# Block 1 of a two-block network: selection cut into pieces, forget logarithms moved, bias rows on ScalarE, branch sums a pair behind, modulation products spread

## The chip, the cores and the metric

The kernel runs on one core of one Trainium2 chip. The metric is device time in microseconds (us) of one execution, as the median of several runs. PE is TensorE, ACT is ScalarE, DVE is VectorE, POOL is GpSimd and SP is SyncE, which issues the weight transfers.

## The reference, cut to what matters

Two blocks run one after the other on 256 tokens of width 1024, two layers each. The change is in block 1 alone. One of its layers is:

```
mod = c @ mod_w[l] + mod_b[l]                      # 6 vectors of 1024: sh1, sc1, g1, sh2, sc2, g2
h = rmsnorm(x) * (1 + sc1) + sh1
q_a,k_a,v_a,q_i,k_i,w_i,q_f,k_f,v_f,f_f,gates = split(h @ w_in[l])
score = sum_h w_i[h] * relu(q_i[h] @ k_i.T / 8)    # selection: keep the 64 best keys of each query
o_a = softmax(q_a @ k_a.T / 8 over the kept keys) @ v_a          # "sparse", 8 heads
cum = cumsum(log_sigmoid(f_f + forget_bias))       # forget logarithms, summed over tokens
o_b = softmax(q_f @ k_f.T / 8 + cum[q] - cum[k], causal) @ v_f   # "fox", 8 heads
x = x + g1 * ((sigmoid(gates_a) * (o_a @ w_branch_a) + sigmoid(gates_b) * (o_b @ w_branch_b)) @ w_out)
h = rmsnorm(x) * (1 + sc2) + sh2
x = x + g2 * (conv_ffn(h, w_up, conv_w, conv_b) @ w_down)
```

Everything is float32.

## The kernel before, in words

**Data and products.** Activations lie feature-major (128 features by 256 tokens). Every float32 matrix product is made of three fp32r products, high by high, high by low and low by high. A weight block is 128x1024 (eight 128x128 pieces). SP brings blocks in pairs, as chunks of 1 MB, into a ring of 5 (`ring`); ACT copies a block to its high part (`w_hi`, L1562) and DVE subtracts to get the low part (`w_lo`, L1894), up to six blocks ahead of PE (`SPLIT`). A feature tile of `h @ W` is 24 matmuls of 256 columns on PE (`linear`, L1254, lines L1269, L1270, L1275).

**Order.** `plan` (L178) writes down one list of steps. Each engine walks the same list and carries out its part of each step in that order, waiting on semaphores; so the list fixes the order on every engine. Ahead of its part of a step, an engine splits the weight blocks that the step allows (`split_to`). PSUM has 7 banks, handed out in turn (`n_bank % 7`), so a step waits until the user seven banks earlier has been read out, and one bank (`sums`) for column sums and for the attention output.

**The attention stage of a layer.** Token-major products make v, the small columns and the rotated q and k. `idx` scores the keys: PE, then relu on ACT, then weighted sums on DVE. `cum` turns the forget logarithms into prefix sums: DVE writes four copies `lf32` (L2069), PE multiplies by a triangle (L1381 to L1383). `decay2` (L2077) makes from the sums, on DVE, the rows `rhs32` and the eight row sets `lhs32` that a fourth matmul adds to every fox logit (L1410). Then come four fox q tiles, four fox k tiles (`qkf`), and the selection `topk` (L2116): per query tile t, eight rounds of an 8-wide maximum and a replacement on DVE, then the mask. `att` writes four logit steps (`lg`, two heads each, one bank each, L1407 to L1412 on PE, masked on DVE at L2153) and the exponentials on ACT; `att_out` writes transposes (`tp`, L1421), their copies to SBUF (even ones on DVE, odd ones on ACT), the products with v (`pv`, L1439) and the division (`no`, L2182). Between these steps `gate()` puts the 16 gate tiles (24 dense matmuls each), whose tanh goes to `sig`.

The calls are, for fox with query tile 0 and 1 (f0, f1) and sparse (s0, s1), in this order: logits f0, logits f1, output f0, logits s0, output f1, turn f0 (`ot`), logits s1, output s0, turn f1, output s1, turn s0, a gate, turn s1, a gate. The two `topk` steps stand ahead of all this, one between the q and the k tiles, one behind the k tiles.

**Behind the attention.** `y1` makes, per j of 8, the two branch tiles, gated sums on DVE, and their high part `m_hi` on ACT (L1720) and low part `m_lo` on DVE (L2207); `wo1` multiplies by w_out, the first three tiles as one group. The norm is `stat` (squares on ACT), `root` (sums on PE, L1331 and L1334; root on ACT and DVE) and `norm` (h and its halves). The feed-forward has 22 `up` steps of two tiles and 8 `dn` tiles of 22 pieces.

**Modulation.** `mod` vectors are made in 40 parts behind a start that makes two of the six for layer 0: a part is one 1 MB chunk from the ring, 16 small matmuls on PE (L1350) and a copy on ACT (`modacc`, L1609). After four parts `modred` (L1354) sums them with one-column matmuls (L1362). A queue in fixed order is emptied by `some_mod()`: three times early in the attention, after every second gate, once in `y1`, in `up` only for what the layer itself still needs, and after every `dn` tile of layer 0.

Of the kernel before, what the change touches and what calls it, by code (L numbers as in the profile page):

```python
# [44 lines left out]
KF = FF // P  # L45
TOPK = 64
CHUNK = 64
OQ, OK_, OV = 0, 512, 576
# [129 lines left out]
def plan():  # L178
# [99 lines left out]

    def norm(kind, after, src, i=None, rooted=False, **more):

        if i is None:
            i = stats(after, src)
        if not rooted:
            root(i, kind)
        hn = p.count("h_norm") if kind in ("mod", "gain", "mem", "mem2") else None
        p.add("norm", mode=kind, i=i, hn=hn, src=src, **more)


# [30 lines left out]
    for l in range(L1):  # L319
        norm("mod", None, "x", x_stats, rooted=l == 0, l=l, which=0,  # L320
             early=shifted if l == 0 else None)
# [29 lines left out]
        def bias(h):  # L351
            if l == 0:
                p.add("bias", hp=h, ps=p.full_bank())
# [6 lines left out]
        for q in range(2):  # L360
            ev2 += pair("tm", qa[2 * q:2 * q + 2], what="qa", q=q)
            bias(1 + q)
        p.add("rope", grp=1, after=ev2, l=l)
        turned_i = [p.add("tr", grp=0, j=j, n=min(2, 5 - j), ps=p.full_bank(), l=l).ps for j in (0, 2, 4)]
# [10 lines left out]
        bcum = p.full_bank()  # L375
        p.add("cum", ps=bcum, l=l)
        p.add("decay2", l=l, ps=bcum, turned=turned_a)
        idx(1)
        qf = plain("w_in", l, OQF, 4)
        qk = [fm("qkf", qf[j], what="q", j=j, l=l).ps for j in range(4)]  # L380
        p.add("topk", t=0, l=l, W=P)
        some_mod()
        kf = plain("w_in", l, OKF, 4)
        qk += [fm("qkf", kf[j], what="k", j=j, l=l).ps for j in range(4)]
        p.add("topk", t=1, l=l, W=2 * P)
        gates = []
        gi = iter(range(16))

        def gate():
            j = next(gi, None)  # L390
            if j is None:
                return
            if j % 2 == 0:
                gates.extend(plain("w_in", l, OG + P * j, 2))
            fm("gate1", gates[j], j=j, l=l)
            if j % 2:
                some_mod()
# [495 lines left out]
def program(nc, weights, small, const, levels, buckets, far, x_t, mem_t, pos, scratch, out):  # L893
    p = schedule()
    ctx = ExitStack()
    with ctx:
# [159 lines left out]
        f_log = sem("f_log_done")  # L1056
        decay_ready = sem("decay_ready")
        bias32 = sem("bias32_ready")
        qk_hi = sem("fox_qk_hi_done")
# [490 lines left out]
        def _(act):  # L1550
# [102 lines left out]
            def decay(st):  # L1653
# [26 lines left out]
            def gate1(st):  # L1680
                wait_ready(act, st.ps)
                if st.j == 7:
                    act.wait_ge(mask_ready, 2 * (st.l + 1))
                act.activation(sig[:, st.j, :], bank[st.ps.bank][:, 0:S], ACT.Tanh,
                               scale=0.5).then_inc(taken[st.ps.bank], 1)
# [22 lines left out]
            def ot(st):  # L1708
                wait_ready(act, st.ps)
                n = st.H // 2  # L1710
                if st.H == 4:
# [6 lines left out]
                               ACT.Copy).then_inc(o_hi, 1)  # L1718

            def y1(st):  # L1720
# [137 lines left out]
            def hgn(st):  # L1858
# [4 lines left out]

            do = dict(setup=setup, bias=bias, mod=mod, stat=stat, root=root, norm=norm, tm=tm, decay=decay, idx=idx, tr=tr,
                      qkf=qkf, gate1=gate1,
                      ex=ex, tp=tp, ot=ot, y1=y1, up=up, upend=upend, load_bias=load_bias, p2=p2, cb=cb, hf=hf, z=z,
                      zend=zend, gate2=gate2, br=br, m2end=m2end, wo2=wo2, lnsum=lnsum, lnend=lnend, hgf=hgf, hgscan=hgscan,
# [11 lines left out]
        def _(ve):  # L1879
# [188 lines left out]

            def cum(st):  # L2069
                ve.wait_ge(f_log, st.l + 1)  # L2070
                for r in range(4):
                    m = ve.scalar_tensor_tensor(lf32[:, :, r, :], fx[:], 0.0, fln[:], ALU.min, ALU.subtract)
                    if r < 3:
                        own.inc(m)
                m.then_inc(decay_ready, 1)

            def decay2(st):  # L2077
                wait_ready(ve, st.ps)
                for u in st.turned:
                    wait_ready(ve, u)  # L2080
                f = bank[st.ps.bank][0:32, 0:S]
                s0, l0, low = CO["sel_rhs"][0], CO["sel_lhs"][0], CO["sel_lo"][0]
                step(ve.tensor_copy(cum_h[:], f))
                step(ve.scalar_tensor_tensor(cum_x[:], cum_h[:].bitcast(F32), co[0:32, low:low + 1], f, ALU.mult, ALU.add))
                own.inc(ve.tensor_scalar(rhs32[:], cum_x[:], co[0:32, s0:s0 + 1], co[0:32, s0 + 1:s0 + 2], ALU.mult,
                                         ALU.add))
                for h in range(8):
                    m = ve.tensor_scalar(lhs32[:, h, :], cum_x[:], co[0:32, l0 + h:l0 + h + 1],
                                         co[0:32, l0 + 8 + h:l0 + 9 + h], ALU.mult, ALU.add)
                    if h < 7:  # L2090
                        own.inc(m)
                m.then_inc(taken[st.ps.bank], 1)
                wait_taken(ve, st.ps)
                ve.sem_inc(bias32, 1)

# [20 lines left out]
            def topk(st):  # L2116
# [3 lines left out]
                work, gt, eq = selw[:, 0, 0:W], selw[:, 1, 0:W], selw[:, 2, 0:W]  # L2120
                ve.wait_ge(scored, (2 * st.l + t + 1) * 8)

                step(ve.memset(score[0:CHUNK, t, W - CHUNK:W], NEG))
                for r in range(TOPK // 8):
                    step(ve.max(top8[:], sc if r == 0 else work))
                    if r < TOPK // 8 - 1:
                        step(ve.match_replace(work, top8[:], sc if r == 0 else work, -3e38))
                own.inc(ve.tensor_scalar(gt, sc, top8[:, 7:8], 0.0, ALU.is_gt, ALU.add, accum_out=tcnt[:, 0:1]))
# [83 lines left out]
            def y1(st):  # L2212
# [12 lines left out]
            def wo1(st):  # L2225
                if st.j == 0:
                    m_low(st.l, KD - 1)
                wait_ready(ve, st.ps)
# [247 lines left out]
            def m2end(st):  # L2476
# [3 lines left out]
                      rope=rope, decay=decay,  # L2480
                      cum=cum, decay2=decay2, qkf=qkf,
                      idx=idx, topk=topk, lg=lg, ex=ex, tp=tp, no=no, ot=ot, y1=y1, wo1=wo1, dn=dn, up=up, upend=upend,
# [76 lines left out]
```

## Time and profile before

| | |
|---|---|
| median of 3 runs | 1663.98 us (1662.65 to 1668.76) |
| the profiled execution | 1672.67 us, of which 1670.9 us is the span from the first to the last instruction |
| mean granted TensorE clock | 0.961 of full |
| PE busy | 1568.5 us (94%) |
| DVE, ACT busy | 1149.1 us (69%), 821.1 us (49%) |

Block 1 ends at about 970 us of the span. Layer 0's attention stage lies between about 35 and 234 us, its branch and output tiles to 285, its feed-forward to 504; layer 1's attention stage between 517 and 700, its feed-forward behind 756. The granted clock has two levels in this trace, 1.00 (2.4 GHz) and 0.50 (1.2 GHz); a stretch that shows a value between has part of each.

### The profile page before, as it was taken

The numbers are of one execution on the slowest core, as the hardware profiler recorded it, in microseconds if no ns is written. First come the engines' busy times: TensorE is split into PE (matmuls) and PEld (weight loads), VectorE is DVE, ScalarE is ACT, GpSimd is POOL, SyncE is SP. The second block draws the span as 40 slices with busy tenths as digits, with TensorE's granted clock in tenths as the row PEclk, the third lists the DMA queues.
The fourth block names the chain that finished last, engine by engine and source line by source line (L and its number), as shares of the span: only waits on it lengthen the run. The fifth ranks groups of instructions, "written<-read, shape, count | busy, mean of one in ns | idle before, by whom it ended". The sixth has DMA issues, their size and how long they took to land. (4 is left out here: it accounts for less than half of the span.)

```text
span 1670.9 us, 31558 instructions
## 1 busy us (share of the span) xinstructions
PE 1568.5 (94%) x12768; PEld 1495.0 (89%) x12768; DVE 1149.1 (69%) x2178; ACT 821.1 (49%) x1493; POOL 57.4 (3%) x60
## 2 busy tenths in 40 slices
PE   5989998999998899999999989999999798999997
PEld 4878998999987888998999988899999788998997
DVE  5665456788535674467887676977877659777874
ACT  3533544565434434445555554464445654644453
POOL 1000001000000000010000110000000100000000
PEclk8987999999998989999999999999999999999999
DMA  9642455465564444454655543253345432543430
GB/s 396 248 151 111 194 194 185 152 228 202 190 265 167 163 176 173 182 202 145 228 208 184 193 172 134 102 194 134 127 177 177 152 126 102 183 146 129 175 127 25
DMA packets 42047, 288.87 MB, mean 173 GB/s; under 512 B 4624, under 2 KB 6672, under 8 KB 7472
## 3 DMA queue, kind: packets, MB, share of 16 engines
q1 hardware_dynamic: 38880, 280.83, 45.2%
q10 hardware_dynamic: 3024, 6.03, 1.0%
q8 instruction: 102, 1.67, 0.4%
q14 instruction: 41, 0.34, 0.1%
HBM read 284.75 MB, written 2.10 MB: 172 GB/s over the span
## 5 line engine op out<-in xcount | busy, mean ns | idle before, releaser
L1894 DVE TENSOR_TENSOR w_lo<-ring,w_hi 128x1024 fp32r<-128x1024 f32 x436 | 526.6, 1229 | 314.7 <-ACT w_hi L1562 313.4
L1269 PE MATMUL bank<-h_hi,w_hi 128*128 128x256 f32 x2256 | 642.1, 292 | 11.3 <-ACT h_hi L1627 7.4
L1270 PE MATMUL bank<-h_hi,w_lo 128*128 128x256 f32 x2256 | 631.8, 287 | 0.0
L1275 PE MATMUL bank<-h_lo,w_hi 128*128 128x256 f32 x2256 | 583.7, 287 | 0.0
L1562 ACT ACTIVATE w_hi<-ring 128x1024 fp32r<-128x1024 f32 x436 | 447.5, 1052 | 94.6 <-PE bank L1275 93.7
L1269 PEld LDWEIGHTS bank<-h_hi,w_hi 128*128 128x128 f32 x2256 | 443.1, 196 | 23.8 <-issue 20.3
L1270 PEld LDWEIGHTS bank<-h_hi,w_lo 128*128 128x128 f32 x2256 | 443.5, 197 | 0.5 <-issue 0.5
L1275 PEld LDWEIGHTS bank<-h_lo,w_hi 128*128 128x128 f32 x2256 | 414.2, 196 | 0.2
L1269 PE MATMUL bank<-a_hi,w_hi 128*128 128x256 f32 x352 | 99.8, 284 | 0.0
L1270 PE MATMUL bank<-a_hi,w_lo 128*128 128x256 f32 x352 | 98.7, 280 | 0.0
L1275 PE MATMUL bank<-a_lo,w_hi 128*128 128x256 f32 x352 | 98.6, 280 | 0.0
L1307 PE MATMUL bank<-w_hi,h_hi 128*128 128x256 f32 (+1 forms) x304 | 88.4, 294 | 5.5 <-ACT h_hi L1627 4.6
L1308 PE MATMUL bank<-w_lo,h_hi 128*128 128x256 f32 (+1 forms) x304 | 87.3, 291 | 0.0
L1269 PE MATMUL bank<-y_hi,w_hi 128*128 128x256 f32 x304 | 83.6, 281 | 0.0
L1270 PE MATMUL bank<-y_hi,w_lo 128*128 128x256 f32 x304 | 82.9, 279 | 0.0
L1313 PE MATMUL bank<-w_hi,h_lo 128*128 128x256 f32 (+1 forms) x304 | 82.5, 289 | 0.0
L1275 PE MATMUL bank<-y_lo,w_hi 128*128 128x256 f32 x304 | 78.9, 281 | 0.0
L1738 ACT ACTIVATE conv_a<-bank,sm 128x256 f32<-128x256 f32 x44 | 24.8, 564 | 104.7 <-PE bank L1275 104.7
L1350 PE MATMUL bank<-ring,c_wide 128*32 128x256 f32 x736 | 52.2, 405 | 19.8 <-DMA ring<-weights 19.8
L1269 PEld LDWEIGHTS bank<-a_hi,w_hi 128*128 128x128 f32 x352 | 66.7, 189 | 3.3 <-issue 3.3
L1307 PEld LDWEIGHTS bank<-w_hi,h_hi 128*128 128x128 f32 x304 | 61.0, 201 | 8.9 <-issue 7.6
L1270 PEld LDWEIGHTS bank<-a_hi,w_lo 128*128 128x128 f32 x352 | 66.6, 189 | 0.0
(334 smaller groups left out, 2407.2 us busy)
## 6 DMA issues: line engine op xcount, KB each, us to landing
ring<-weights SPq DMA_DIRECT2D x266, 1024.0 KB, 4.9
pos_bias<-scratch ACTq DMA_DIRECT2D x4, 512.0 KB, 5.9
x<-x_t ACTq DMA_DIRECT2D x1, 1024.0 KB, 6.1
scratch<-line ACTq DMA_DIRECT2D x1, 1024.0 KB, 8.8
mem_x<-mem_t ACTq DMA_DIRECT2D x1, 1024.0 KB, 6.4
out_t<-x SPq DMA_DIRECT2D x2, 512.0 KB, 2.7
co<-const SPq DMA_DIRECT2D x1, 462.0 KB, 6.5
levels_f<-levels ACTq DMA_DIRECT2D x1, 448.0 KB, 11.2
```

The source lines that it names most:

```text
L1269: pe.matmul(to, WH[:, b % SPLIT, o, :], hi[:, k, :], start=(i == 0), stop=False)
L1270: pe.matmul(to, WL[:, b % SPLIT, o, :], hi[:, k, :], start=False, stop=False)
L1275: last = pe.matmul(to, WH[:, b % SPLIT, o, :], lo[:, k, :], start=False, stop=(i == n - 1))
L1307: pe.matmul(o, q, WH[:, s:s + m.n, k, :], start=(k == 0), stop=False)
L1308: pe.matmul(o, q, WL[:, s:s + m.n, k, :], start=False, stop=False)
L1313: last = pe.matmul(o, q, WH[:, s:s + m.n, k, :], start=False, stop=(k == KD - 1))
L1350: m = pe.matmul(to[q:q + 32, 0:256], cpad[:, k, :], w[:, k, :], start=(k < 4), stop=(k >= 4), tile_position=(0, q))
L1562: act.activation(WH[:, b % SPLIT], ring_half(b), ACT.Copy).then_inc(w_hi, 1)
L1738: act.activation(to[:, st.j % 3, :], bank[u.bank][:, 0:S], ACT.Identity, scale=ss(("conv_w", st.l, 2), c), bias=ss(("conv_b", st.l), c)).t ...
L1894: ve.tensor_tensor(WL[:, b % SPLIT], ring_half(b), WH[:, b % SPLIT].bitcast(F32), ALU.subtract).then_inc(w_lo_v, 1)
```

## The change

- The selection of a query tile is five pieces instead of one step: four with two rounds each, one with the mask. Each of the first pieces stands behind a gate (`choosing`): two in the f0 logits, two in the f1 logits, one in the f0 output (this completes tile 0), two in the f1 output. Of the last three for tile 1, one stands behind the f1 output, two behind the turn of f0; the s1 logits follow.
- Six gates instead of four stand in the fox logits (behind three of each four logit steps), two instead of three in each fox output.
- The four copies of the forget logarithms (`lf`) are made on DVE ahead of the second rotation, and `idx(1)` stands ahead of `decay2`. The eight row sets `lhs32` are made by ACT, and DVE frees the bank of the prefix sums before that.
- In `y1` ACT makes the high part of a pair one pair later, DVE the low part two pairs later.
- A modulation part stands before and one behind the `norm` step of three norms (layer 1's first, both layers' second) if the queue isn't empty. `up` empties the queue at every odd j, so layer 0 there takes 11 parts instead of 4; `dn` keeps one per tile. Layer 1's gates and `y1` take none any more.

```diff
+    def gap_mod():
+        if queue and not state["summed"]:
+            mod(*queue.pop(0))
+
+    def norm(kind, after, src, i=None, rooted=False, mods=False, **more):
...
         if not rooted:
             root(i, kind)
+        if mods:
+            gap_mod()
         hn = p.count("h_norm") if kind in ("mod", "gain", "mem", "mem2") else None
         p.add("norm", mode=kind, i=i, hn=hn, src=src, **more)
+        if mods:
+            gap_mod()
...
+        p.add("lf", l=l)
         p.add("rope", grp=1, after=ev2, l=l)
...
         p.add("cum", ps=bcum, l=l)
+        idx(1)
         p.add("decay2", l=l, ps=bcum, turned=turned_a)
-        idx(1)
...
-            if j % 2:
+            if j % 2 and queue and queue[0] > (0,9,9) and len(queue) > 4 or j % 2 and l == 0:
                 some_mod()
-        f0 = att("fox", l, 0, 8, P, 0, qk, v_taken, [gate, None, gate, None])
-        f1 = att("fox", l, 1, 8, 2 * P, 1, qk, v_taken, [gate, None, gate, None])
-        att_out(f0, [gate, gate, gate])
+
+        def choosing():
+            gate()
+            choose()
+        f0 = att("fox", l, 0, 8, P, 0, qk, v_taken, [choosing, gate, choosing, None])
+        f1 = att("fox", l, 1, 8, 2 * P, 1, qk, v_taken, [choosing, gate, choosing, None])
+        att_out(f0, [choosing, gate])
         s0 = att("sparse", l, 0, 8, P, 0, turned_a, ev[:2])
-        att_out(f1, [gate, gate, gate])
+        att_out(f1, [choosing, choosing])
+        choose()
         ots = [att_turn(f0, 4)]
+        choose(len(chosen))
         s1 = att("sparse", l, 1, 8, 2 * P, 1, turned_a, ev[:2])
...
-        norm("mod", None, "x", made, l=l, which=1)
+        norm("mod", None, "x", made, l=l, which=1, mods=True)
...
-            if j % 4 == 2 and queue and queue[0][0] == l:
+            if j % 2 and queue:
                 some_mod()
...
+            def decay2(st):                                  # on ACT
+                act.wait_ge(bias_rows, st.l + 1)
+                l0 = CO["sel_lhs"][0]
+                for h in range(8):
+                    m = act.activation(lhs32[:, h, :], cum_x[:], ACT.Identity, scale=co[0:32, l0 + h:l0 + h + 1],
+                                       bias=co[0:32, l0 + 8 + h:l0 + 9 + h])
+                m.then_inc(bias32, 1)
...
             def y1(st):                                      # on ACT
-                if st.br:
-                    act.wait_ge(y_sum, st.n + 1)
-                    act.activation(MH[:, st.j, :], ysum[:, 4 + st.j % 2, :], ACT.Copy, scale=0.5).then_inc(m_hi, 1)
+                if st.br and st.j:
+                    m_high(st.l, st.j - 1)
...
+                if st.part == 0:
+                    ve.wait_ge(scored, (2 * st.l + t + 1) * 8)
+                    step(ve.memset(score[0:CHUNK, t, W - CHUNK:W], NEG))
+                if st.part < TOP_PARTS:
+                    for r in range(st.part * TOP_ROUNDS, (st.part + 1) * TOP_ROUNDS):
+                        step(ve.max(top8[:], sc if r == 0 else work))
+                        if r < TOPK // 8 - 1:
+                            step(ve.match_replace(work, top8[:], sc if r == 0 else work, -3e38))
+                    return
...
             def y1(st):                                      # on DVE
...
+                if not st.br and st.j >= 2:
+                    m_low(st.l, st.j - 2)
                 if st.br:
-                    if st.j:
-                        m_low(st.l, st.j - 1)
+                    if st.j >= 2:
+                        ve.wait_ge(m_lo, st.l * KD + st.j - 1)
                     wait_taken(ve, st.ps)
                     wait_taken(ve, st.other)
                     tt(ysum[:, 4 + st.j % 2, :], ysum[:, b - 1, :], ysum[:, b, :], ALU.add).then_inc(y_sum, 1)
```

## Rows read from the trace of the kernel before

**Rows 1.** The page, a group of ACT: count, us busy, mean ns, idle.
```profile
L1738 ACT ACTIVATE conv_a<-bank,sm 128x256 f32<-128x256 f32 x44 | 24.8, 564 | 104.7 <-PE bank L1275 104.7
```

**Rows 2.** Waits of PE and ACT: releaser, us in total, times, longest.
```profile
PE bank L1381 <- DVE lf L2072: 8.5, 2, 4.2
PE bank L1269 <- ACT h_hi L1627: 7.4, 2, 3.7
...
PE bank L1407 <- DVE kf_lo L2101: 4.8, 2, 2.4
...
PE bank L1269 <- DVE w_lo L1894: 3.7, 2, 1.8
...
ACT m_hi L1723 <- DVE ysum L1899: 42.8, 16, 3.3
```

**Rows 3.** Windows: us, busy PE, PEld, DVE, ACT, POOL, clock, DMA share, GB/s.
```profile
97.00:103.80 6.80, 5.87 (x25) 4.39 (x26) 4.94 (x17) 1.08 (x2) 0.00 (x0) 0.50 0.41 157
131.20:172.10 40.90, 40.90 (x228) 35.59 (x229) 20.05 (x72) 12.62 (x40) 0.00 (x0) 0.71 0.37 144
155.10:161.90 6.80, 6.80 (x31) 6.35 (x30) 1.63 (x9) 0.00 (x0) 0.00 (x0) 0.50 0.01 2
...
602.20:635.00 32.80, 32.80 (x209) 27.79 (x209) 19.38 (x66) 9.19 (x27) 0.00 (x0) 0.84 0.34 125
300.00:425.00 125.00, 125.00 (x1070) 122.13 (x1069) 107.20 (x185) 76.12 (x130) 0.00 (x0) 1.00 0.55 203
```

**Rows 4.** Timeline, PE, prefix sums: start, us, instruction, [idle before <-releaser].
```profile
97.93 0.60 PE L1381 MATMUL bank<-co,lf 128*32 128x128 f32 x2 [4.24 <-DVE lf L2072]
...
99.32 3.95 PE L1392 MATMUL bank<-qi_t 64*128 64x256 f32 x16
```

**Rows 5.** Timeline, DVE: prefix sums and scores, then selection of tile 1.
```profile
95.08 2.36 DVE L1894 TENSOR_TENSOR w_lo<-ring,w_hi 128x1024 fp32r<-128x1024 f32 x2 [4.66 <-ACT w_hi L1562]
...
99.42 0.41 DVE L2083 CAST cum_hi<-bank 32x256 fp32r<-32x256 f32 x1 [1.64 <-PE bank L1383]
...
100.70 2.66 DVE L2088 TENSOR_SCALAR lhs<-cum_parts,co 32x256 fp32r<-32x256 f32 x8
103.51 0.35 DVE L2111 TENSOR_SCALAR score<-relu,wis 128x256 f32<-128x256 f32 x1
...
107.08 1.01 DVE L2114 SCALAR_TENSOR_TENSOR score<-relu,wis,score 128x256 f32<-128x256 f32 x2 [0.48 <-DVE score L2114]
...
135.26 0.43 DVE L2125 MAX8 top<-selw 128x8 f32<-128x256 f32 x1
...
141.43 0.28 DVE L2153 CUSTOM_DVE_ANT_0 logits<-bank,co 128x128 f32<-128x128 f32 x1
```

**Rows 6.** Timeline, ACT, the last fox k tile.
```profile
127.98 0.38 ACT L1677 ACTIVATE kf_hi<-bank 128x256 fp32r<-128x256 f32 x1 [1.54 <-PE bank L1275]
```

**Rows 7.** Timeline, DVE: turn of f0, and s0's first copy.
```profile
200.49 0.69 DVE L1899 TENSOR_TENSOR o_lo<-bank,o_hi 128x512 fp32r<-128x512 f32 x1 [0.38 <-ACT o_hi L1716]
...
204.80 0.42 DVE L2180 COPY probs_t<-bank 128x256 f32<-128x256 f32 x1
```

**Rows 8.** Timeline, PE, the same place: s1's logits, s0's first product.
```profile
199.68 2.10 PE L1412 MATMUL bank<-qa_t 64*128 64x256 f32 x16
...
205.37 0.63 PE L1439 MATMUL sums<-v_a,probs_t 128*128 128x64 f32 x4
```

**Rows 9.** Timeline, PE, the end of layer 0's feed-forward.
```profile
492.64 1.68 PE L1350 MATMUL bank<-ring,c_wide 128*32 128x256 f32 x16 [2.47 <-DMA ring<-weights]
...
503.11 1.07 PE L1350 MATMUL bank<-ring,c_wide 128*32 128x256 f32 x16
506.64 3.54 PE L1362 MATMUL bank<-co,modacc 128*128 128x1 f32 x16 [2.46 <-ACT modacc L1609]
...
517.31 0.55 PE L1307 MATMUL bank<-w_hi,h_hi 128*128 128x256 f32 x1 [3.62 <-ACT h_hi L1627]
```

**Rows 10.** Timeline, ACT, there: the last two squares of the norm.
```profile
506.40 0.71 ACT L1596 ACTIVATE h_val<-x 128x256 f32<-128x256 f32 x2
```

More of the change, by code:

```diff
@@ L46 @@
 TOPK = 64
+TOP_PARTS = 4
+TOP_ROUNDS = TOPK // 8 // TOP_PARTS
 CHUNK = 64
@@ L277, in root @@
         p.add("root", i=i, n=None if state["all_by_pe"][i] else state["added"][i], atts=p.counts.get("att", 0), mode=mode)
-    def norm(kind, after, src, i=None, rooted=False, **more):
+    def gap_mod():
+        if queue and not state["summed"]:
+            mod(*queue.pop(0))
+    def norm(kind, after, src, i=None, rooted=False, mods=False, **more):
         if i is None:
@@ L319, in plan @@
     for l in range(L1):
-        norm("mod", None, "x", x_stats, rooted=l == 0, l=l, which=0,
+        norm("mod", None, "x", x_stats, rooted=l == 0, l=l, which=0, mods=l > 0,
              early=shifted if l == 0 else None)
@@ L376, in plan, with choose @@
         p.add("cum", ps=bcum, l=l)
+        idx(1)
         p.add("decay2", l=l, ps=bcum, turned=turned_a)
-        idx(1)
[L379 to L385, printed above, removed]
+        qk = []
+        chosen = [(t, part) for t in range(NT) for part in range(TOP_PARTS + 1)]
+        def choose(n=1):
+            for _ in range(n):
+                t, part = chosen.pop(0)
+                p.add("topk", t=t, part=part, l=l, W=P * (t + 1))
+        for what, c0 in (("q", OQF), ("k", OKF)):
+            w = plain("w_in", l, c0, 4)
+            for j in range(4):
+                qk.append(fm("qkf", w[j], what=what, j=j, l=l).ps)
+            if what == "q":
+                some_mod()
         gates = []
@@ L395, in gate @@
             fm("gate1", gates[j], j=j, l=l)
-            if j % 2:
+            if j % 2 and queue and queue[0] > (0, 9, 9) and len(queue) > 4 or j % 2 and l == 0:
                 some_mod()
-        f0 = att("fox", l, 0, 8, P, 0, qk, v_taken, [gate, None, gate, None])
-        f1 = att("fox", l, 1, 8, 2 * P, 1, qk, v_taken, [gate, None, gate, None])
-        att_out(f0, [gate, gate, gate])
+        def choosing():
[4 more added lines that the diff above has]
+        att_out(f0, [choosing, gate])
         s0 = att("sparse", l, 0, 8, P, 0, turned_a, ev[:2])
-        att_out(f1, [gate, gate, gate])
+        att_out(f1, [choosing, choosing])
+        choose()
         ots = [att_turn(f0, 4)]
+        choose(len(chosen))
         s1 = att("sparse", l, 1, 8, 2 * P, 1, turned_a, ev[:2])
@@ L1057, in program @@
         decay_ready = sem("decay_ready")
+        bias_rows = sem("bias_rows_ready")
         bias32 = sem("bias32_ready")
@@ L1682, in gate1 @@
                 if st.j == 7:
+                    act.wait_ge(scored, 16 * (st.l + 1))
+                if st.j == 11:
                     act.wait_ge(mask_ready, 2 * (st.l + 1))
@@ L1718, in ot, with m_high, wo1 @@
                                ACT.Copy).then_inc(o_hi, 1)
+            def m_high(l, j):
+                act.wait_ge(y_sum, l * KD + j + 1)
+                act.activation(MH[:, j, :], ysum[:, 4 + j % 2, :], ACT.Copy, scale=0.5).then_inc(m_hi, 1)
             def y1(st):
-                if st.br:
-                    act.wait_ge(y_sum, st.n + 1)
-                    act.activation(MH[:, st.j, :], ysum[:, 4 + st.j % 2, :], ACT.Copy, scale=0.5).then_inc(m_hi, 1)
+                if st.br and st.j:
+                    m_high(st.l, st.j - 1)
+            def wo1(st):
+                if st.j == 0:
+                    m_high(st.l, KD - 1)
             def up_tanh(prev):
@@ L1862, in hgn @@
                 act.activation(hb[:, 6:8, :], hb[:, 6:8, :], ACT.Exp, scale=-0.5).then_inc(hg_guess, 1)
-            do = dict(setup=setup, bias=bias, mod=mod, stat=stat, root=root, norm=norm, tm=tm, decay=decay, idx=idx, tr=tr,
+            do = dict(setup=setup, bias=bias, mod=mod, stat=stat, root=root, norm=norm, tm=tm, decay=decay, idx=idx, tr=tr, decay2=decay2,
                       qkf=qkf, gate1=gate1,
-                      ex=ex, tp=tp, ot=ot, y1=y1, up=up, upend=upend, load_bias=load_bias, p2=p2, cb=cb, hf=hf, z=z,
+                      ex=ex, tp=tp, ot=ot, y1=y1, wo1=wo1, up=up, upend=upend, load_bias=load_bias, p2=p2, cb=cb, hf=hf, z=z,
                       zend=zend, gate2=gate2, br=br, m2end=m2end, wo2=wo2, lnsum=lnsum, lnend=lnend, hgf=hgf, hgscan=hgscan,
@@ L2067, in decay, with lf @@
                 ve.scalar_tensor_tensor(fab[:], fx[:], -1.0, fx[:], ALU.mult, ALU.max).then_inc(f_abs, 1)
-            def cum(st):
+            def lf(st):
                 ve.wait_ge(f_log, st.l + 1)
@@ L2081, in decay2 @@
                 f = bank[st.ps.bank][0:32, 0:S]
-                s0, l0, low = CO["sel_rhs"][0], CO["sel_lhs"][0], CO["sel_lo"][0]
+                s0, low = CO["sel_rhs"][0], CO["sel_lo"][0]
                 step(ve.tensor_copy(cum_h[:], f))
                 step(ve.scalar_tensor_tensor(cum_x[:], cum_h[:].bitcast(F32), co[0:32, low:low + 1], f, ALU.mult, ALU.add))
[L2085 to L2094, printed above, removed]
+                step(ve.tensor_scalar(rhs32[:], cum_x[:], co[0:32, s0:s0 + 1], co[0:32, s0 + 1:s0 + 2], ALU.mult,
+                                      ALU.add))
+                ve.sem_inc(taken[st.ps.bank], 1)
+                own.wait()
+                ve.sem_inc(bias_rows, 1)
             def qkf(st):
@@ L2120, in topk @@
                 work, gt, eq = selw[:, 0, 0:W], selw[:, 1, 0:W], selw[:, 2, 0:W]
[L2121 to L2127, printed above, removed]
+                if st.part == 0:
[7 more added lines that the diff above has]
+                    return
                 own.inc(ve.tensor_scalar(gt, sc, top8[:, 7:8], 0.0, ALU.is_gt, ALU.add, accum_out=tcnt[:, 0:1]))
@@ L2226, in wo1 @@
                 if st.j == 0:
+                    m_low(st.l, KD - 2)
                     m_low(st.l, KD - 1)
@@ L2480, in _ @@
                       rope=rope, decay=decay,
-                      cum=cum, decay2=decay2, qkf=qkf,
+                      lf=lf, decay2=decay2, qkf=qkf,
                       idx=idx, topk=topk, lg=lg, ex=ex, tp=tp, no=no, ot=ot, y1=y1, wo1=wo1, dn=dn, up=up, upend=upend,
```

## The prediction

> **What bounds the kernel now.** I read the page first: PE is busy 94% of the span, DVE 69%, ACT 49%. So an edit is worth what it takes from PE's idle time or from the time that PE runs at the lower clock; work taken from DVE or ACT is worth nothing by itself. Then the waits of PE. In block 1 four of them belong to steps of the change: 8.5 us for the forget logarithms, 4.8 us for the low part of the fox k tiles, 3.7 us for a weight split and 7.4 us for h behind a norm [rows 2]; each is two waits, one per layer, and the same wait for h stands at the layer boundary in another line, 3.62 us [rows 9]. ACT's waits show 42.8 us for the gated sums of `y1` [rows 2]. Then windows with the clock: behind the start of the fox logits layer 0 runs 40.9 us at a mean of 0.71, so (1 - 0.71) x 40.9 = 11.9 us of full-speed work is lost there; layer 1 loses 0.16 x 32.8 = 5.2 us [rows 3]. PE isn't idle there: between 155.1 and 161.9 it is busy throughout, at 0.50.
>
> **Prefix sums.** Before, PE idles 4.24 us and then needs from 97.93 to 103.27 for the sums and the second scores, at 0.50 [rows 3, 4]. The wait is DVE's order: `lf` stands behind two weight splits that end at 97.44 [rows 5]. Ahead of the rotation it costs DVE the same 0.4 us under PE's dense products. PE then goes on at once, at full clock: the sixteen score matmuls took 3.95 us [rows 4], sixteen of that shape at full clock 2.10 us [rows 8], the prefix sums shrink alike from 1.4 to 0.7; 2.9 us with a semaphore delay. What is late next: the third q tile claims the bank of the sums. A tile is 24 matmuls, 2.8 us by 1070 in 125 us [rows 3], so PE asks at 93.7 + 2.9 + 5.6 = 102.2; DVE, now scoring first, ends its splits at 97.44, scores 4.5 us (103.51 to 108.1), makes its three rows in 1.3 us [rows 5] and frees the bank at 103.3. PE waits about 1 us. Gain 9.6 - 2.9 - 1.0 = 5.7 us a layer, **11** in all. Ends: 13 without that wait; 7.6 if the short products lower the clock for 3.4 us (1.7 lost).
>
> **Bias rows on ACT.** DVE loses 2.66 us [rows 5]. ACT gains eight instructions; the nearest row with scale and bias from memory takes 564 ns on four times the partitions [rows 1], so at most 4.5 us, at least 8 x 0.33 = 2.7 as on DVE. ACT is late by that and by its wait for DVE; behind it are queued the copies of the q tiles and the splits of later blocks. Six blocks lie split ahead of PE, 6 x 2.8 = 17 us of work: costed at nothing. Without that cover it costs up to 4.5 us a layer.
>
> **Selection no longer between q and k.** PE waits 2.40 us for the last k tile because DVE still catches up [rows 2]. Without that, the high part is ready at 128.36 [rows 6], the low part takes 0.42, the signal 0.25: PE resumes at 129.1, having idled 1.15 us. Gain 1.25 a layer, **2.5**. Ends 0 and 4.8.
>
> **Gates in the logits.** Three gates of dense products instead of two separate the fox logits. No row shows which mix keeps the clock up. Ends: 0 and the 17.1 us lost now. Some long low-density runs stay (the last logits of f0 with the first of f1; in layer 0 a `modred`; transposes and products of a fox output, which loses a gate), so I keep 7 us of loss and take **10**.
>
> The Trainium skill, "TensorE: Matmul & The Clock Gate", section "Why this matters for your kernels", has the clock drop come from gaps in which PE idles. By that alone the regrouping would bring nothing. The trace disagrees for 155.1 to 161.9 [rows 3], where no gap stands ahead, which is why I give the regrouping a gain.
>
> **The end of tile 1's selection.** This is the price. Three pieces (rounds five and six, seven and eight, the mask) now stand on DVE between the division of f1 and the logits of s1: 135.26 to 141.43, 6.2 us [rows 5]. Behind them are queued s1's masking and the copy of s0's first transpose, for which PE's first s0 product waits: the copy ends at 205.22, the product starts at 205.37 [rows 7, 8], so nothing is to spare. DVE's 0.38 us wait for the turn of f0 absorbs a little [rows 7]. PE, which has only logits, two transposes and a gate to do, idles 5.8 us. After an idle of 4.24 us the clock stood at 0.50 for 6.8 us [rows 3, 4], up to 3.4 us lost; I take 2.5, and 0.2 for products that follow their transposes more closely. Loss 8.5 a layer, **-17**. Ends: -11.6 (idle alone), -20.5 (full clock loss and a second wait in layer 1, where no modulation part fills the next step). The first seven pieces cost nothing: each is at most 2 us on DVE beside a gate of 2.8 us on PE.
>
> **Branch sums.** ACT waits 2.6 us per pair for DVE's sum (42.8 over 16 [rows 2]) and splits late; PE pays 1.83 us per layer ahead of w_out [rows 2]. A pair later the wait is gone: **3.7**. Ends 0 and 3.7. The last two low parts now come after the stage, but the group needs them only behind six eighths of its products.
>
> **Modulation parts.** Forty before and after. Six stand in gaps where PE waits for h: 6 x 1.07 us [rows 9] = 6.4. At the layer boundary the second chunk's ring place comes free only with a split behind the last `dn` tile, so I take 1 us off: **5.4**, ends 2 and 6.4. The seven more in `up` replace as many in attention, each 1.07 us on a PE that is busy in both: nothing. No `modred` is left behind the last `dn` tile. Before, PE ended its part at 504.18, waited 2.46 us, summed for 3.54 us and finished the norm's sums at 517.31 - 3.62 = 513.69 [rows 9]. After, these wait only for the last squares at 507.1 [rows 10] plus about 0.7: 5.9 sooner, less 1.8 for the `modred` made elsewhere at full clock, **4.1**. Ends 0 and 5.9.
>
> **Sum.** 11 + 2.5 + 10 - 17 + 3.7 + 5.4 + 4.1 = 19.7 us. The profiled execution took 1672.67 us, so 1653.0 by its measure; it is 8.7 us above the median of the runs, and the same saving from 1663.98 gives 1644.
>
> **Rivals.**
> *The clock doesn't recover:* the regrouped logits run as slowly as before. For it: logits, `modred` and transposes still follow each other. Against it: the same products stood at 0.84 in layer 1 and at 0.71 in layer 0 [rows 3], so how they meet counts. The sum loses its 10 us: 1654. Chance 0.18. The rule of the Trainium skill's page "TensorE: Matmul & The Clock Gate" named above would give this time too.
> *The tail is hidden:* the change does all it says, and DVE gets through the last three pieces without PE noticing, because PE is held elsewhere in the same stretch. Against it: PE runs ahead of DVE there now. The 17 us stay: 1627. Chance 0.12.
> *The ring starves in `up`, and the kernel is slower:* eleven chunks join the 22 of layer 0's `up`. Price: in `dn`, with a part per tile, one part waited 2.47 us for its chunk and then took 1.68 instead of 1.07 [rows 9], 3.1 us. Eleven such are 34 us: 1678. It turns the sign at 19.7 / 11 = 1.8 us per part. Against it: `up` moves 203 GB/s at a DMA share of 0.55 [rows 3]; seven more megabytes over some 132 us add about 55 GB/s, a share near 0.70. Chance 0.10.
> *My forecast:* 0.60.
>
> **How the numbers follow.** The likeliest case has its own range 1635 to 1655 (the clock term 4 to 15, the tail -20 to -12, the others moving less). The range reaches to the clock rival on one side and part of the way to the hidden tail on the other: 1630 to 1661. About 0.5% (8.3 us) is what a measurement of this kernel tells from no change. Faster by more, below 1655.7: 0.54 of my 0.60, all of the hidden tail, half of the clock rival, 0.75. Same: the other half and 0.06 of mine, 0.15. Slower: the starved ring, 0.10.
>
> **What would show it.** Right: no wait of PE for `lf`; a new wait of about 1 us for the bank of the sums ahead of the third q tile; 1.1 us instead of 2.4 for the k tile; a new wait of some 6 us, twice, at s0's first product (L1439 in its old numbering), released by a copy on DVE, with the clock at 0.50 behind it; no wait of w_out for a split; norm gaps of about 1.5 us with two parts inside; the mean clock of layer 0's logits above 0.8. Wrong: parts in `up` waiting for DMA; ACT's splits late behind the bias rows, seen as PE waiting for `w_lo` in the k tiles; a clock that falls in new places.

## The result and the profile after

The changed kernel takes 1654.74 us as the median of four runs (1650.54 to 1656.02), beside 1666.37 for the kernel before on the same chip: a ratio of 0.994, 95% interval 0.9921 to 0.996. The change makes the kernel faster by about 10 us (11.6 by these two medians) where 20 were forecast. Its profiled execution took 1650.54 us, with a span of 1648.7 and a mean clock of 0.972 (before 0.961). All lines have moved: L1269 is L1293, L1270 L1294, L1350 L1374, L1381 L1405, L1407 L1431, L1421 L1445, L1439 L1463.

The waits of PE and, last, one of ACT, in the changed kernel (releaser, us in total, times, longest):

```profile
PE sums L1463 <- DVE probs_t L2218: 24.6, 11, 5.4
...
PE bank L1293 <- ACT h_hi L1651: 3.7, 2, 1.9
...
PE bank L1431 <- DVE kf_lo L2137: 2.3, 2, 1.1
PE bank L1293 <- DVE o_lo L1940: 2.2, 2, 1.5
...
PE bank L1293 <- DVEq L2128: 1.0, 2, 0.5
...
ACT m_hi L1756 <- DVE ysum L1940: 10.2, 8, 1.4
```

Set beside [rows 2], the wait for `lf` is gone, the one for `kf_lo` is 1.1 us instead of 2.4, that for h behind the norms is halved, w_out waits for no split, and ACT's wait for the gated sums falls from 42.8 to 10.2. In their place stand waits for transposed copies: 18.0 of the 24.6 us lie in block 1, where before there were none (the other 6.6 lie in block 2, where before had 6.4). Further there are twice 0.5 us ahead of the third q tile (`DVEq`) and 2.2 us for a bank that DVE reads late.

PE's timeline in the changed kernel, layer 0 (start, us, instruction, idle before): prefix sums and scores, f0's output, s0's first product, w_out, the second norm, the layer boundary.

```profile
92.37 0.41 PE L1405 MATMUL bank<-co,lf 128*32 128x128 f32 x2
...
93.14 2.10 PE L1416 MATMUL bank<-qi_t 64*128 64x256 f32 x16
...
169.94 1.46 PE L1463 MATMUL sums<-v_f,probs_t 128*128 128x64 f32 x8 [2.42 <-DVE probs_t L2218]
...
191.42 0.39 PE L1293 MATMUL bank<-h_hi,w_hi 128*128 128x256 f32 x1 [0.71 <-DVE o_lo L1940]
...
200.01 1.09 PE L1463 MATMUL sums<-v_a,probs_t 128*128 128x64 f32 x4 [5.45 <-DVE probs_t L2218]
...
254.32 1.84 PE L1386 MATMUL bank<-co,modacc 128*128 128x1 f32 x16
256.03 0.36 PE L1293 MATMUL bank<-m_hi,w_hi 128*128 128x256 f32 x1
...
280.82 1.93 PE L1374 MATMUL bank<-ring,c_wide 128*32 128x256 f32 x32
284.61 0.35 PE L1293 MATMUL bank<-h_hi,w_hi 128*128 128x256 f32 x1 [1.86 <-ACT h_hi L1651]
...
502.15 1.84 PE L1386 MATMUL bank<-co,modacc 128*128 128x1 f32 x16
...
507.04 1.07 PE L1374 MATMUL bank<-ring,c_wide 128*32 128x256 f32 x16
509.78 1.07 PE L1374 MATMUL bank<-ring,c_wide 128*32 128x256 f32 x16 [1.67 <-DMA ring<-weights]
510.78 0.39 PE L1331 MATMUL bank<-w_hi,h_hi 128*128 128x256 f32 x1
```

The sixteen score matmuls take 2.10 us instead of 3.95 [rows 4]. w_out starts right behind the sums of the modulation. Two parts (1.93 us) lie in the norm's gap with 1.86 us of idle left. At the layer boundary the second part waits 1.67 us for its chunk. From the first work behind the last tile of the feed-forward to the first product with h it is 8.6 us (502.15 to 510.78), with two more parts in it, instead of 14.2 (503.11 to 517.31 [rows 9]).

Windows of the changed kernel (us, busy time of PE, PEld, DVE, ACT, POOL, clock, DMA share, GB/s): prefix sums and scores, then the stretch around s0's first product in either layer.

```profile
92.30:95.40 3.10, 3.10 (x26) 2.43 (x25) 1.56 (x2) 2.92 (x5) 0.00 (x0) 1.00 0.00 0
197.80:204.60 6.80, 4.59 (x22) 4.62 (x23) 1.82 (x10) 5.06 (x19) 0.00 (x0) 0.50 0.01 2
662.00:668.80 6.80, 3.86 (x18) 3.89 (x19) 2.43 (x12) 4.33 (x18) 0.00 (x0) 0.50 0.00 0
```

The scores now run at the full clock (0.50 in [rows 3]); the work behind the 5.45 us waits runs at 0.50.

DVE's timeline in the changed kernel: a mask piece in f0's output, and the late pieces of tile 1.

```profile
166.38 1.23 DVE L1935 TENSOR_TENSOR w_lo<-ring,w_hi 128x1024 fp32r<-128x1024 f32 x1 [5.27 <-ACT w_hi L1586]
167.53 0.34 DVE L2166 TENSOR_SCALAR_CACHE_REDUCE selw<-score,top 128x128 f32<-128x128 f32 x1
...
169.47 0.42 DVE L2218 COPY probs_t<-bank 128x256 f32<-128x256 f32 x1
...
188.72 0.42 DVE L2162 MAX8 top<-selw 128x8 f32<-128x256 f32 x1
...
190.67 0.69 DVE L1940 TENSOR_TENSOR o_lo<-bank,o_hi 128x512 fp32r<-128x512 f32 x1
191.28 0.42 DVE L2162 MAX8 top<-selw 128x8 f32<-128x256 f32 x1
...
195.73 0.43 DVE L2191 CUSTOM_DVE_ANT_0 logits<-bank,selmask 128x256 f32<-128x256 f32 x1 [0.17 <-DVE selmask L2172]
...
199.44 0.42 DVE L2218 COPY probs_t<-bank 128x256 f32<-128x256 f32 x1
```

From 188.72 to 195.7 DVE works on the last three pieces almost alone; s1's masking and the copy for s0 come behind them, as forecast. The first three rows are a wait that the prediction did not have: DVE waits 5.27 us for ACT's part of a weight split, which ACT does behind the exponentials; then DVE does the low part, the 1.9 us mask piece (167.53 to 169.47), and last the copy for which PE has waited 2.42 us (3.87 in layer 1).

### The profile page after: what moved, and what is told of

Read it like the earlier page. It is cut to its first block and busy times, and to the rows that moved or that the text cites. A ratio compares the mean times of both kernels' runs of the same rounds, so it can differ in the third digit from the quotient of the medians.

```text
span 1648.7 us, 31569 instructions
## 1 busy us (share of the span) xinstructions
PE 1553.2 (94%) x12768; PEld 1482.2 (90%) x12768; DVE 1144.8 (69%) x2162; ACT 828.0 (50%) x1509; POOL 58.1 (4%) x60
## 3 DMA queue, kind: packets, MB, share of 16 engines
q8 instruction: 102, 1.67, 0.4%
## 5 line engine op out<-in xcount | busy, mean ns | idle before, releaser
L1293 PE MATMUL bank<-h_hi,w_hi 128*128 128x256 f32 x2256 | 639.2, 291 | 10.9 <-ACT h_hi L1651 3.7
L1294 PE MATMUL bank<-h_hi,w_lo 128*128 128x256 f32 x2256 | 628.5, 286 | 0.0
L1293 PEld LDWEIGHTS bank<-h_hi,w_hi 128*128 128x128 f32 x2256 | 440.3, 195 | 24.8 <-issue 16.8
L1294 PEld LDWEIGHTS bank<-h_hi,w_lo 128*128 128x128 f32 x2256 | 440.3, 195 | 0.5 <-issue 0.5
L1293 PE MATMUL bank<-a_hi,w_hi 128*128 128x256 f32 x352 | 99.4, 282 | 0.0
L1294 PE MATMUL bank<-a_hi,w_lo 128*128 128x256 f32 x352 | 98.2, 279 | 0.0
L1293 PE MATMUL bank<-y_hi,w_hi 128*128 128x256 f32 x304 | 83.6, 281 | 0.0
L1294 PE MATMUL bank<-y_hi,w_lo 128*128 128x256 f32 x304 | 82.8, 278 | 0.0
L1293 PEld LDWEIGHTS bank<-a_hi,w_hi 128*128 128x128 f32 x352 | 66.2, 188 | 3.3 <-issue 3.3
L1374 PE MATMUL bank<-ring,c_wide 128*32 128x256 f32 x736 | 51.2, 401 | 17.6 <-DMA ring<-weights 17.6
L1294 PEld LDWEIGHTS bank<-a_hi,w_lo 128*128 128x128 f32 x352 | 66.2, 188 | 0.0
L1299 PEld LDWEIGHTS bank<-a_lo,w_hi 128*128 128x128 f32 x352 | 66.2, 188 | 0.0
```

The costliest lines, as they stand in the source:

```text
L1293: pe.matmul(to, WH[:, b % SPLIT, o, :], hi[:, k, :], start=(i == 0), stop=False)
L1294: pe.matmul(to, WL[:, b % SPLIT, o, :], hi[:, k, :], start=False, stop=False)
L1299: last = pe.matmul(to, WH[:, b % SPLIT, o, :], lo[:, k, :], start=False, stop=(i == n - 1))
L1374: m = pe.matmul(to[q:q + 32, 0:256], cpad[:, k, :], w[:, k, :], start=(k < 4), stop=(k >= 4), tile_position=(0, q))
```

## The experiments

**Both kernels once more.** No edit.

> The kernel before once more, unchanged, for a second profiled execution. Theory 1 (the saving was carried over wrongly: the profiled execution of before, 1672.67 us, lost more to the lower clock than its other runs, and my clock term of 10 us was read off it): ratio 1.000, but this profiled execution takes 1660 to 1668 us, its stretches of 0.50 in layer 0 behind the prefix sums lie elsewhere and sum to less than the 34 us of the first, so the clock lost there is 5 to 9 us instead of 15. Rival (the first profile was typical and the changed kernel's profile was the lucky one): the same stretches again within 3 us, and the execution at 1668 us or more.

Before again: 1664.47 us, ratio 0.999 (0.9972 to 1.0008); its profiled execution took 1661.16 us, as theory 1 has it.

> The changed kernel once more, unchanged. Theory 1: ratio 0.993 to 0.995; the waits of PE are those of its first profile within 0.3 us each (about 5.4 us twice at the first sparse product, 2.4 and 3.9 us at a late product of the fox output, 0.5 us at the third q tile), since they are set by the order on DVE, while the half-clock stretches lie elsewhere. Rival (the changed kernel's first profile, 1650.54, was lucky): this profiled execution takes 1655 us or more with over 100 us at 0.50.

After again: 1653.27 us, ratio 0.9921 (0.9894 to 0.9948), with the same waits (5.46 us at s0's first product). The result stands: 10 to 13 us. The clock of the fox logits is another matter. Each row is a stretch of one length that starts at the same work, placed by the end of the last fox k tile's high part: layer 0's 40.9 us and layer 1's 32.8 us of [rows 3]. First before again, with the place of the busy 6.8 us at 0.50 of [rows 3] as its third row:

```profile
126.60:167.50 40.90, 40.90 (x285) 35.33 (x286) 21.56 (x75) 16.18 (x48) 0.00 (x0) 0.88 0.37 143
590.45:623.25 32.80, 32.80 (x209) 27.81 (x208) 19.39 (x66) 9.20 (x27) 0.00 (x0) 0.84 0.33 124
150.50:157.30 6.80, 6.80 (x63) 5.94 (x63) 2.94 (x11) 1.44 (x3) 0.00 (x0) 1.00 0.01 2
```

The changed kernel's first profile:

```profile
123.66:164.56 40.90, 40.90 (x314) 35.52 (x313) 17.26 (x63) 15.61 (x46) 0.00 (x0) 0.97 0.47 171
590.20:623.00 32.80, 32.80 (x203) 29.03 (x204) 14.70 (x54) 11.07 (x29) 0.00 (x0) 0.90 0.27 97
```

And its second:

```profile
120.80:161.70 40.90, 40.90 (x263) 35.10 (x262) 14.94 (x51) 12.09 (x31) 0.00 (x0) 0.80 0.33 129
592.98:625.78 32.80, 32.80 (x215) 29.04 (x216) 16.13 (x58) 11.07 (x29) 0.00 (x0) 0.95 0.27 97
```

One kernel shows 0.71 and 0.88 in the same stretch, the other 0.97 and 0.80. The loss of 11.9 us in layer 0, from which the prediction took most of its gain, was 0.12 x 40.9 = 4.9 us in the next execution.

A higher clock in the logits can stand beside a lower one behind them. So here is the whole stage, from the last k tile to the branch tiles, layer 0 and layer 1: before, before again, then the changed kernel's first and second profile. Layer 0 has the same 800 matmuls in all four; layer 1 has 160 fewer in the changed kernel, whose modulation parts have moved.

```profile
128.40:233.90 105.50, 103.35 (x801) 92.66 (x801) 51.03 (x141) 45.01 (x117) 0.00 (x0) 0.89 0.41 160
600.00:699.50 99.50, 97.41 (x800) 87.19 (x800) 51.07 (x141) 45.01 (x117) 0.00 (x0) 0.95 0.45 170
123.80:223.40 99.60, 97.44 (x800) 87.22 (x800) 50.95 (x141) 44.88 (x117) 0.00 (x0) 0.95 0.44 170
588.20:687.80 99.60, 97.45 (x801) 87.23 (x801) 51.13 (x141) 45.09 (x118) 0.00 (x0) 0.95 0.44 170
120.80:230.60 109.80, 100.40 (x800) 89.57 (x800) 56.65 (x170) 44.73 (x118) 0.00 (x0) 0.92 0.39 149
588.00:691.00 103.00, 90.29 (x640) 83.67 (x641) 56.31 (x167) 41.72 (x109) 0.00 (x0) 0.90 0.24 88
118.00:232.00 114.00, 104.22 (x800) 93.02 (x800) 56.47 (x170) 44.87 (x117) 0.00 (x0) 0.88 0.37 143
590.80:692.20 101.40, 88.25 (x640) 81.63 (x641) 56.26 (x167) 41.68 (x109) 0.00 (x0) 0.92 0.25 89
```

By (1 - clock) x length the kernel before loses about 17 and 10 us there, the changed kernel about 19 and 22. Its PE idles 22 and 23 us there, the kernel before 4.

**The selection whole again, the rest changed** (`whole`): the five pieces of a tile stand together at its place of before, and the later calls find none left.

```diff
-            for _ in range(n):
+            for _ in range(min(n, len(chosen))):
...
+            choose(TOP_PARTS + 1)
             if what == "q":
                 some_mod()
```

> The changed kernel with the selection in one piece per tile again, one ahead of the second group of feature tiles and one behind the k tiles as before; gates, forget logarithms, bias rows, sums and modulation as in the changed kernel. Theory 1 (cutting the selection costs about 9 us a layer and brings 1.25 a layer): faster than the changed kernel by 10 to 20 us, ratio to before 0.982 to 0.988; PE waits 2.4 us per layer for the last k tile again and 0.2 us or less at the first sparse product. Rival (the cut is what lets the gates keep the clock up): 0.993 or more, with the fox logits of layer 0 below 0.8 of the clock.

1638.78 us, ratio 0.9834 (0.9809 to 0.9859), on the chip of the two runs above. Cutting the selection thus costs 0.9921 - 0.9834 = 0.0087, 14.5 us (about 6 either way). In this kernel PE's wait for the k tile is longer than before:

```profile
PE bank L1432 <- DVE kf_lo L2138: 9.5, 2, 4.8
```

The cut takes 9.5 - 2.3 = 7.2 us of that away, so its own price is 14.5 + 7.2 = 21.7 us. The trace agrees with the 14.5: in the stage from the last k tile to the branch tiles PE idles 13 us in `whole` and 22 to 23 in the changed kernel, and the loss by the clock is about 16 us beside 19 to 22.

**The pieces spread earlier** (`spread`; f1 as f0 in the logits):

```diff
+                if what == "k" and j < 3:
+                    choose()
-        f0 = att("fox", l, 0, 8, P, 0, qk, v_taken, [choosing, gate, choosing, None])
+        f0 = att("fox", l, 0, 8, P, 0, qk, v_taken, [choosing, choosing, choosing, None])
-        att_out(f0, [choosing, gate])
+        att_out(f0, [gate, gate])
-        att_out(f1, [choosing, choosing])
-        choose()
+        att_out(f1, [gate, choosing])
```

> The changed kernel with the pieces of the selection placed earlier: three behind the first three k tiles, one behind each of the six gates of the fox logits, the last behind the second gate of the f1 output; none behind f1's division and none in the f0 output. Theory 1 (the mask pieces on DVE are what PE waits for): the waits at sparse and fox products of 5.45, 0.71 and 2.42 us in layer 0 and 5.45, 1.5 and 3.9 us in layer 1 go, 19 us, and up to 10 us of half clock behind them; 1630 to 1640 us, ratio to before 0.978 to 0.987. Rival (the time is set by the clock in the attention and PE's waits are filled by it): no more than 5 us faster than the changed kernel, 0.991 or more.

1635.17 us, ratio 0.9815 (0.979 to 0.9839): below both kernels, and not to be told from `whole`. Not all of the 19 us of waits went: those for transposed copies in block 1 fall from 18.0 to 7.0 us, those for the bank from 2.2 to 0.7, and the k tile's rise from 2.3 to 4.0. The pieces can be placed so that no net cost can be told; that they gain anything over the uncut selection isn't shown.

**Each of the other parts alone, on the kernel before.** Four kernels on one chip. `gates_only` (f1 as f0):

```diff
-        f0 = att("fox", l, 0, 8, P, 0, qk, v_taken, [gate, None, gate, None])
+        f0 = att("fox", l, 0, 8, P, 0, qk, v_taken, [gate, gate, gate, None])
-        att_out(f0, [gate, gate, gate])
+        att_out(f0, [gate, gate])
```

> The kernel before with one part of the change alone: three gates instead of two in each fox logit group, two instead of three in each fox output; the selection stays whole. The prediction's clock term says 10 us less, a ratio of 0.994. Theory 1 (that term was mis-sized, because it was read from one execution whose clock in layer 0's logits was lower than in others): within 4 us of before, 0.9975 to 1.0025. Rival (the term was right and another of the terms failed): 0.992 to 0.996.

1665.86 beside 1664.31 us, ratio 1.001 (0.9994 to 1.0026): from 1.0 us gained to 4.3 lost. The two stretches in its profile, 0.87 and 0.84 beside 0.88 and 0.84 before:

```profile
128.75:169.65 40.90, 40.90 (x282) 35.18 (x283) 22.30 (x74) 12.49 (x32) 0.00 (x0) 0.87 0.39 144
593.05:625.85 32.80, 32.80 (x219) 28.67 (x218) 18.57 (x62) 9.55 (x29) 0.00 (x0) 0.84 0.42 166
```

Over the whole stage of its profile the clock is 0.95 in both layers, as in before again. Regrouping the gates, alone, moves neither the clock nor the time. `prefix_only`, with `lhs32` on ACT:

```diff
+        p.add("lf", l=l)
         p.add("rope", grp=1, after=ev2, l=l)
...
+        idx(1)
         p.add("decay2", l=l, ps=bcum, turned=turned_a)
-        idx(1)
```

> The kernel before with the forget logarithms ahead of the rotation, the second scores ahead of the bias rows, and the bias rows on ACT; nothing else. The prediction's term says 11 us less, 0.9934: no wait of PE for the logarithms, about half a microsecond of wait left ahead of the third q tile, and the second scores at full clock. If theory 1 holds and the other terms were right, it shows here in full (0.992 to 0.995). Rival (the gain is smaller because only the idle of 4.2 us per layer goes, and the low clock turns up elsewhere): 5 to 8 us, 0.995 to 0.997.

1658.98 us, 0.9961 (0.9942 to 0.9979): 6.5 us (3.5 to 9.7), as in the rival, but for another reason. The wait for `lf` is gone, and PE comes so much earlier to the k tile, where DVE is held by the uncut selection:

```profile
PE bank L1409 <- DVE kf_lo L2106: 9.5, 2, 4.8
```

Against 4.8 us in all before [rows 2], 4.7 us are given back there; 6.5 + 4.7 = 11.2, about 3 either way, beside the forecast 11. `sums_only`: the edit of `y1` alone.

> The kernel before with only the branch sums' high part one pair later and their low part two pairs later. The prediction's term says 3.7 us less, 0.9978, from the wait of 1.83 us per layer ahead of w_out. Rival (a wait of 1.8 us also costs a stretch at the lower clock, which goes too): 6 us or more, under 0.9965. If the wait is filled by something else: no change, 1.000.

1660.93 us, 0.9972 (0.9951 to 0.9992): 4.7 us (1.3 to 8.2), forecast 3.7. `mods_only`: `gap_mod`, the parts in `up`, the condition in `gate()`.

> The kernel before with only the modulation parts placed as in the change: two in each of three norm gaps, one at every odd step of the feed-forward's first product, fewer behind the gates. The prediction's two terms say 9.5 us less, 0.9943. Theory 1 has this in full (0.993 to 0.9955). Rival (the parts in the gaps lengthen the step behind them, or the clock after them): under 5 us, above 0.997.

1656.04 us, 0.9952 (0.9935 to 0.9968): 8.0 us (5.3 to 10.8), forecast 9.5.

**The regrouping taken back where all else is changed** (`old_gates`: `whole` with the gate lists of before).

> The run called whole (selection in one piece per tile, everything else of the change) with the gates put back where they were before: two in each fox logit group, three in each fox output. Done alone, the regrouping moved nothing (0.9994 to 1.0026), the forget logarithms gave 6.5 us, the branch sums 4.7 and the modulation parts 8.0: 19.2 us together, where whole is 26 to 28 us faster than before. Theory 1 (the regrouping is worth nothing anywhere, the parts help each other): as fast as whole, 0.981 to 0.986. Rival (the regrouping pays only beside the other parts): the sum of the three, 0.9885 within 0.003.

1638.46 us, 0.9848 (0.9821 to 0.9876), as `whole`: the regrouping brings 0.9848 - 0.9834 = 0.0014, 2.3 us (about 6 either way, on two chips). No gain can be told there either, and 10 us are ruled out.

**Where the cut's price sits.** `short_tail` puts a piece behind all six gates of the fox logits, so that one piece instead of three stands between f1's output and s1 (f1 as f0):

```diff
-        f0 = att("fox", l, 0, 8, P, 0, qk, v_taken, [choosing, gate, choosing, None])
+        f0 = att("fox", l, 0, 8, P, 0, qk, v_taken, [choosing, choosing, choosing, None])
```

> The changed kernel with all six gates of the fox logits followed by a selection piece instead of four, so that only one piece (tile 1's mask) is left between the fox output and the sparse logits instead of three. If the three late pieces are what the cut selection costs (the prediction's tail term, 17 us), PE's 5.45 us waits at s0's first product go and the time is 12 to 17 us below that of the changed kernel: 0.982 to 0.986 of before. Rival (the pieces cost where they stand, wherever that is: masking and copies come late elsewhere): within 4 us of the changed kernel, 0.990 to 0.995.

1649.04 us, 0.9904 (0.9873 to 0.9935): 3 to 6 us below the changed kernel (0.9921 and 0.994), not 12 to 17; the rival holds. Its waits:

```profile
PE sums L1463 <- DVE probs_t L2218: 18.4, 12, 3.9
...
PE bank L1293 <- DVE o_lo L1940: 3.6, 3, 1.7
```

The 5.45 us waits are gone, but 24.6 us have become 18.4 and the bank's 2.2 have become 3.6: 4.8 us less in all. f0's copies are late (3.16 us in layer 0, 1.18 and 3.89 in layer 1), by the pieces that now stand in front of them.

`spread_two` is `spread` with two pieces behind k tiles and one more in f1's output; `spread_one` has one behind a k tile and one in f0's output.

> The run called spread with two pieces instead of three behind fox k tiles and one more behind the second fox output. PE's wait for the low part of the last fox k tile, 2.0 us per layer in spread, should fall to 1.1 as in the changed kernel, and nothing else should move: 1 to 3 us below spread, 0.980. If one more piece in the output costs as much there: the same as spread, 0.9815.

> As spread_two, with one piece behind a fox k tile and one behind the first gate of the first fox output, where the changed kernel has one and PE waits 2.4 and 3.9 us for a late transposed copy. If that piece is what makes the copy late, this wait comes back and the time is 4 to 7 us above spread_two, 0.983 to 0.985; if the weight split behind the exponentials alone makes it late, no difference.

1638.53 us, 0.9851 (0.982 to 0.9883), and 1641.65, 0.9863 (0.9835 to 0.9892). In `spread_two` the k wait falls to 1.1 as expected, with no gain in time over `spread` that could be told. In `spread_one` the wait in f0's output is back (3.17 and 3.89 us); the times differ by 3.1 us in the right direction, inside the intervals.

## Why the prediction was wrong, step by step

| term | forecast, us | measured, us | from |
|---|---|---|---|
| prefix sums, and k tile | 11 + 2.5 | 13.7 (about 3 either way) | `prefix_only` 6.5, and 7.2 of wait (`whole`, after) |
| gates in the logits | 10 | -1.7 (-4.3 to 1.0) | `gates_only` |
| end of the selection | -17 | -21.7 (about 6 either way) | `whole`, after |
| branch sums | 3.7 | 4.7 (1.3 to 8.2) | `sums_only` |
| modulation parts | 5.4 + 4.1 | 8.0 (5.3 to 10.8) | `mods_only` |
| all | 19.7 | 10 to 13 | after, twice |

The measured terms add up to 3.0 us, not to 10 to 13: the parts bring 6 to 8 us more together than one by one (below).

**Gates in the logits: the step that failed.** The prediction read 17.1 us of loss in the fox logits from one execution, assumed that dense gates between them would recover 10, and so took 10 into the sum. The regrouping gained nothing alone (1.0 us gained to 4.3 lost) and nothing that can be told among the other parts (`old_gates` against `whole`). No run has the old gates beside the cut selection; for the changed kernel itself the whole stage speaks, which loses 19 and 22 us, 4.2 of them behind s0's first product, beside 17 and 10 before (7 to 12 in the three kernels that spread the pieces). The sign that the prediction set for this term, a clock above 0.8 in layer 0's logits, came in the first profile (0.97) and stood at the edge in the second (0.80); it looked at too short a stretch. Without this term the sum is 9.7 us and the forecast 1654.3; measured was 1654.74. That is the rival in which the clock doesn't recover, at 1654. So close a fit is luck: the other terms, forecast at 9.7, measure 4.7 one by one, and their gain together makes up the rest. The Trainium skill, "TensorE: Matmul & The Clock Gate", section "What's actually happening", says that at its start one kernel shows a different number of slow matmuls from run to run; the traces show such a difference more than 100 us behind the start too: 0.71 and 0.88 for one kernel in the same stretch, 0.97 and 0.80 for the other. The busy 6.8 us at 0.50, on which the prediction set that page's other rule aside, are at 1.00 in the next execution of the same kernel. They did show that the clock can fall without a gap; they didn't show that the order of the gates causes it.

**Sum.** The saving was worked out against an execution of 1672.67 us and carried in full to the median. Part of what that execution lost was its own, so that part could not be saved from 1663.98: beside the next execution, 11.5 us shorter, it lost 7.0 us more in layer 0's logits and waited 5.2 us longer for weights, as the same wait shows in the first and in the second:

```profile
PE bank L1350 <- DMA ring<-weights: 19.8, 5, 10.3
PE bank L1350 <- DMA ring<-weights: 14.6, 5, 10.4
```

**Prefix sums and the k tile: right together.** 11 + 2.5 forecast; alone the first is worth 6.5, because 4.7 go to the k wait, and the cut selection returns 7.2 there: 13.7. The waits left, 0.5 and 1.1 us, were forecast as 1 and 1.1. The bias rows take ACT 4.05 us, within the forecast 2.7 to 4.5, and hold PE nowhere up; DVE waits 4.6 us per layer for the first q tile's high part behind them.

**The end of tile 1's selection: right in size, incomplete in place.** Forecast 17 with an end at 20.5; 21.7 by the runs. The idle at s0's first product is 2 x 5.45 = 10.9 (forecast 11.6), and what runs there at 0.50 costs half of 4.59 + 3.86, 4.2 us (forecast 5). Missed were the copy in f0's output, 2.42 + 3.87, and the bank, 2.2. A second product in layer 1, which the far end of the term had, waits 0.59; `mods_only`, with the selection whole, has 1.93 there, so the cut need not be its cause. "The first seven pieces cost nothing" was wrong: a piece is shorter than a gate, but DVE reached it late, behind a split that waits for ACT.

**Branch sums and modulation parts: right.** 4.7 and 8.0 beside 3.7 and 9.5. The ring didn't starve: layer 0's `up` has no wait for DMA, and moves 242 GB/s at a share of 0.64, where the prediction had 258 and 0.70. First and last start of `conv_a` on ACT in layer 0 and in layer 1 of the changed kernel:

```profile
L1779 ACT ACTIVATE conv_a<-bank,sm x22: 552/565/566, 296.0 to 426.7; 128x256 f32<-128x256 f32 x22
```

```profile
L1779 ACT ACTIVATE conv_a<-bank,sm x22: 547/565/567, 753.4 to 868.9; 128x256 f32<-128x256 f32 x22
```

130.7 us with eleven parts, 115.5 with none: 1.38 us a part with its share of the sums, where the prediction had 1.07 on either side of the move. That the move itself cost nothing to speak of is shown only by the 8.0 us of `mods_only`. "No `modred` is left behind the last `dn` tile" was wrong: one stands there, but it runs without a wait at the full clock, 1.84 us (502.15), which is what the prediction took off for it.

**What stays open.** The parts alone give 6.5 + 4.7 + 8.0 = 19.2 us, together with the regrouping or without it 25 to 28 (`old_gates`, `whole`). The difference of 6 to 8 us is about as large as the intervals together; some 2 us of it show in the traces. Alone, the moved parts leave layer 1's w_out waiting 4.5 us for low parts and sums, where before it waited 2.2:

```profile
PE bank L1277 <- DVE m_lo L2217: 3.6, 2, 2.0
PE bank L1277 <- DVE ysum L2224: 0.9, 1, 0.9
```

Beside the later branch sums these waits are gone (`whole`). Whether the parts help each other in another way, by the clock for instance, wasn't tried.

## What to carry to other kernels

A loss of clock seen in one execution isn't a loss that a change can win back: look at the same stretch, and at the whole stage around it, in a second execution of the same kernel before it goes into a sum. A piece of work that is shorter than what covers it still costs when its engine gets to it late, so the order of the queue in front of it counts, not only its length. A wait taken away upstream can reappear at the next place where the same engine is behind: the logarithms' wait was worth 11 us only together with the selection's move.

## What the runs showed of the hardware

The mean clock of one 40.9 us stretch, starting at the same work, with PE busy throughout, was 0.71 and 0.88 in two executions of the kernel before, 0.97 and 0.80 in two of the changed one. Over the whole stage the same matmuls lost about 17 and 10 us before. Single runs of the kernel before spread over 1657.55 to 1672.67 us; the execution that the prediction was read from, 1672.67, is as slow as any of them.
